# Gate rows in two buffers and attention rows in four, two weight splits ahead of the last product, and outputs next to scores

### What does this kernel compute?

```python
h = rmsnorm(x); p = h @ w_in                      # one projection for both mixers
o_A = head_rmsnorm(gla(p_A)) * silu(gate)         # gated linear attention, 4 heads
o_B = head_rmsnorm(sigmoid(o) * mlstm(p_B))       # stabilised mLSTM, 4 heads
x = x + concat(o_A, o_B) @ w_out
x = x + (gelu(causal_conv3(h2 @ w_g)) * (h2 @ w_u)) @ w_d      # h2 = rmsnorm(x)
y = rmsnorm(x)                                    # and all final states
```

### What does the change do?

In front, the gate rows get two buffers. `("load", 0)` loads those of steps 0 and 1, and each later `("load", s)` those of step s+1. In the list, `("out", s)` moves behind one more projection unit, so that `("score", s+1)` follows it at once. The order of the units, the loads and the splits is as it was.

In back, the attention rows get four buffers (`OG`), and the transfers of rows 2 and 3 move into the opening sequence. At the end, the last product of `a` and the splits `ffn 0` and `ffn 1` move ahead of the last products of `b`.

```diff
-    for s, n in enumerate((3, 3, 2, 2, 3, 2, 2, 3, 3)):
+    for s, n in enumerate((4, 4, 3, 3, 4, 3, 3, 4, 3)):
...
         if s + 1 < RT:
-            order += rest[:1] + [("score", s + 1)]
-            rest = rest[1:]
+            order += [("score", s + 1)]
...
+            def load_gate(s):
+                sp.dma_start(grin[:, s % 2, :], a["pN"][2, GLA_STEPS[s]]).then_inc(gr_loaded[s % 2], 16)
...
-                    if 0 <= s < RT:
-                        sp.dma_start(grin, a["pN"][2, GLA_STEPS[s]]).then_inc(g["gr_loaded"], 16)
+                    if s == 0:
+                        load_gate(0)
+                    if 0 <= s and s + 1 < RT:
+                        load_gate(s + 1)
...
-                dve.wait_ge(g["gr_loaded"], 16 * (s + 1))
+                dve.wait_ge(gr_loaded[s % 2], 16 * (s // 2 + 1))
...
+OG = 4
...
-    order += [("b", RT - 2, 1), ("turn_b", RT - 1)] + take(len(dense)) + [("b", RT - 1, 0), ("b", RT - 1, 1)]
-    order += [("ffn", m) for m in range(FFN_EARLY)]
+    order += take(len(dense)) + [("b", RT - 2, 1), ("turn_b", RT - 1)]
+    order += [("ffn", m) for m in range(FFN_EARLY - 1)] + [("b", RT - 1, 0), ("b", RT - 1, 1), ("ffn", FFN_EARLY - 1)]
...
-        ogin, hm = sb("og_in", [P, 2, 512]), sb("hidden", [P, 2, 512])
+        ogin, hm = sb("og_in", [P, OG, 512]), sb("hidden", [P, 2, 512])
...
+            load_x(1)
+            load_og(2)
             sp.wait_ge(g["ones_set"], 1)
             load_step(0)
             sp.dma_start(parity[:, :], a["const"][:, C_PARITY:C_PARITY + 2]).then_inc(g["parity_in"], 16)
-            load_x(1)
             load_piece(0)
+            load_og(3)
+            load_x(2)
             load_step(1)
             load_piece(1)
+            load_x(3)
             for x in order:
-                if x[0] == "turn_a" and x[1] + 2 < RT:
+                if x[0] == "turn_a" and x[1] + OG < RT:
                     wait_filled(sp, x)
-                    load_og(x[1] + 2)
-                    load_x(x[1] + 2)
+                    load_og(x[1] + OG)
+                    load_x(x[1] + OG)
```

More of the change, by code:

```diff
@@ L386, in front @@
             [P, H, P], [P, 2, 2, P], [P, 2, 2 * NB], [P, 1, 2, DV], [P, NB, 2, DV], [P, 2, NB, 2 * LB],
-            [P, 2, 6, P], [P, 2, 512], [P, 512], [P, 2, 512])
+            [P, 2, 6, P], [P, 2, 512], [P, 2, 512], [P, 2, 512])
         raw_loaded = [sem(f"raw_loaded{s}") for s in range(2)]
@@ L394, in front @@
         tin_loaded = [sem(f"tin_loaded{s}") for s in range(2)]
+        gr_loaded = [sem(f"gr_loaded{s}") for s in range(2)]
         v_loaded = [sem(f"v_loaded{s}") for s in range(2)]
@@ L397, in front @@
                  "sig_ready powered summed shifted rooted scaled turned hi_done lo_done gate_step act_step "
-                 "abs_ready ln_ready decay_ready expo_ready rows_ready dg_ready ones_ready zeroed gr_loaded state_in state_out "
+                 "abs_ready ln_ready decay_ready expo_ready rows_ready dg_ready ones_ready zeroed state_in state_out "
                  "b_ready upper_ready lower_ready lv_exp q8_ready kx_ready qb_ready qx_ready qm_ready "
@@ L1104, in take_outputs @@
                                       ring.bank(("o", s, e))[:, 0:2 * P].rearrange("p (j f) -> p j f", j=2),
-                                      heads(grin, e), ALU.mult).then_inc(taken["dve"], 1)
+                                      heads(grin[:, s % 2, :], e), ALU.mult).then_inc(taken["dve"], 1)
                 for b in range(v.NS):
@@ L1259, in back @@
         v_in = [sem(f"v_in{s}") for s in range(2)]
-        og_in = [sem(f"og_in{s}") for s in range(2)]
+        og_in = [sem(f"og_in{s}") for s in range(OG)]
         names = ("caus_in parity_in state_in state_out next_in piece_hi piece_split ones_set power_set queries_zeroed roots_step scaled_b "
@@ L1305, in load_og @@
             def load_og(s):
-                sp.dma_start(ogin[:, s % 2, :], a["pN"][2, M_STEPS[s]]).then_inc(og_in[s % 2], 16)
+                sp.dma_start(ogin[:, s % OG, :], a["pN"][2, M_STEPS[s]]).then_inc(og_in[s % OG], 16)
             def load_x(s):
@@ L1534, in updates, with turn @@
                         mm.then_inc(g["filled"], 1)
-            def turn(x, src):
+            def turn(x, src, n):
                 s = x[1]
                 if x[0] == "turn_a":
-                    pe.wait_ge(og_in[s % 2], 16 * (s // 2 + 1))
+                    pe.wait_ge(og_in[s % OG], 16 * (s // OG + 1))
                 else:
@@ L1543, in turn @@
                 for h in range(H):
-                    mm = pe.transpose(out[:, h * P:(h + 1) * P], src[:, s % 2, h * P:(h + 1) * P], ident)
+                    mm = pe.transpose(out[:, h * P:(h + 1) * P], src[:, s % n, h * P:(h + 1) * P], ident)
                 mm.then_inc(g["filled"], 1)
@@ L1570, in _ @@
                 elif name == "turn_a":
-                    turn(x, ogin)
+                    turn(x, ogin, OG)
                 elif name == "turn_b":
-                    turn(x, hm)
+                    turn(x, hm, 2)
                 elif name == "a":
```

### Where does the old version spend its time?

How to read it: one execution, slowest core, us unless ns; L and a number is a source line. 1 busy time by engine, 2 the same in 40 slices (tenths; PEclk the granted TensorE clock), 3 DMA queues, 4 the chain that set the end, 5 groups by cost and what they waited for, 6 DMA issues and landing times.

```text
span 1577.1 us, 21442 instructions
## 1 busy us (share of the span) xinstructions
PE 1476.8 (94%) x8278; PEld 1347.6 (85%) x8278; DVE 596.1 (38%) x1165; ACT 405.8 (26%) x852; POOL 466.2 (30%) x436
## 2 busy tenths in 40 slices
PE   5999999988899588995999999999999999999997
PEld 5988878878888467875989898999999999989896
DVE  6352122445351144442442424333333334242426
ACT  5221232222222113333412121312121212212123
POOL 3310433346442133433323132314131313222220
PEclk9999999988989699996999999999999999999999
DMA  5321532322322844412111110111010101011003
GB/s 195 111 72 47 191 110 73 125 92 78 131 68 79 281 136 153 122 35 66 51 44 41 40 53 27 53 40 53 28 65 27 53 27 53 27 53 36 30 14 125
DMA packets 69244, 122.37 MB, mean 78 GB/s; under 512 B 5536, under 2 KB 41008, under 8 KB 68672
## 3 DMA queue, kind: packets, MB, share of 16 engines
q1 hardware_dynamic: 69184, 121.54, 23.0%
HBM read 92.93 MB, written 28.59 MB: 77 GB/s over the span
## 4 chain that ended last, share of the span: by engine, by line
PE 53%; DVE 1%; POOL 0%; issue 0%; ACT 0%; POOLq 0%
PE bank L93 17%; PE bank L95 17%; PE bank L94 17%; PE bank L1851 1%; DVE x L1959 0%; DVE x L1940 0%; POOL f_diag L1749 0%; ACT w_raw L1835 0%; DVE f_inv L1952 0%; DVE f_ss L1950 0%; ACT f_rstd L1827 0%; POOLq L1745 0%; POOLq L1747 0%; POOLq L88 0%
## 5 line engine op out<-in xcount | busy, mean ns | idle before, releaser
L93 PE MATMUL bank<-f_h2T_hi,w_hi 128*128 128x384 f32 x1056 | 353.2, 335 | 0.1
L95 PE MATMUL bank<-f_h2T_hi,w_lo 128*128 128x384 f32 x1056 | 352.9, 334 | 0.0
L94 PE MATMUL bank<-f_h2T_lo,w_hi 128*128 128x384 f32 x1056 | 352.8, 334 | 0.0
L1764 POOL TENSOR_TENSOR f_a_lo<-f_gate_conv,f_a_hi 128x384 fp32r<-128x384 f32 x66 | 67.1, 1016 | 574.4 <-ACT f_a_hi L1813 574.4
L93 PEld LDWEIGHTS bank<-f_h2T_hi,w_hi 128*128 128x128 f32 x1056 | 198.2, 188 | 0.7 <-issue 0.4
L94 PEld LDWEIGHTS bank<-f_h2T_lo,w_hi 128*128 128x128 f32 x1056 | 198.2, 188 | 0.4
L95 PEld LDWEIGHTS bank<-f_h2T_hi,w_lo 128*128 128x128 f32 x1056 | 198.2, 188 | 0.0
L1940 DVE TENSOR_TENSOR x<-bank,x 128x512 f32<-128x512 f32 x198 | 136.9, 692 | 126.1 <-PE bank L95 126.1
L93 PE MATMUL bank<-w_hi,f_a_hi 128*128 128x512 f32 x396 | 154.4, 390 | 0.4 <-DVE x L1940 0.2
L95 PE MATMUL bank<-w_hi,f_a_lo 128*128 128x512 f32 x396 | 154.3, 390 | 0.0
L94 PE MATMUL bank<-w_lo,f_a_hi 128*128 128x512 f32 x396 | 154.3, 390 | 0.0
(11 more groups left out here) (220 smaller groups left out, 2211.4 us busy)
## 6 DMA issues: line engine op xcount, KB each, us to landing
w_raw<-in_w SPq DMA_DIRECT2D x82, 512.0 KB, 3.5
f_raw<-in_w SPq DMA_DIRECT2D x21, 512.0 KB, 3.4
scratch_pN<-p_n_out SPq DMA_DIRECT2D x36, 256.0 KB, 2.0
scratch_pT<-p_t_out SPq DMA_DIRECT2D x36, 192.0 KB, 1.9
p_arena<-in_x SPq DMA_DIRECT2D x9, 512.0 KB, 7.6
p_arena<-scratch_pN SPq DMA_DIRECT2D x18, 256.0 KB, 4.8
x<-in_x SPq DMA_DIRECT2D x9, 512.0 KB, 5.7
m_t_in<-scratch_pT SPq DMA_DIRECT2D x9, 512.0 KB, 7.4
```

The costliest lines, as they stand in the source:

```text
L93: pe.matmul(out, stat[0], mov[0], start=start, stop=False)
L94: pe.matmul(out, stat[0], mov[1], start=False, stop=False)
L95: return pe.matmul(out, stat[1], mov[0], start=False, stop=stop)
L1764: pool.tensor_tensor(a_lo[:, q, s], gc[:, n % 2, :], a_hi[:, q, s].bitcast(F32), ALU.subtract).then_inc(a_split, 1)
```

### How long did it take before?

| what | us |
|---|---|
| median of 3 runs | 1578.93 |
| the three runs | 1577.9 to 1580.72 |
| the profiled execution | 1578.84 |
| its span | 1577.1 |
| TensorE busy in it | 1476.8 (94%) |
| VectorE, GpSimd, ScalarE busy | 596.1, 466.2, 405.8 |
| front, back, ffn in the span (by their first transfers) | 0 to 515, 515 to 726, 726 to 1577 |

### Faster or slower?

Faster: a run takes 3.0% less time than it did.

The changed kernel takes 1530.36 us (median of 4 runs, 1527.73 to 1537.0), the kernel before beside it 1579.54 (4 runs, 1577.9 to 1580.72): a ratio of 0.9696, 95% interval 0.9662 to 0.9729. That is 49.2 us less, and within 0.4 us of the forecast. The profiled execution took 1527.73, its span is 1525.9.

A forecast was written before the change was run, and what follows sets the result against it. TensorE, busy 94% of the span, was taken as the bound, losing time only in waits and at its lower clock. From 1578.84 us, 36.5, 9 and 3.3 were taken off, giving 1530.0; range 1521 to 1553.

The forecast's parts named there:

- Part 1: Front: gate rows a step ahead and outputs next to the score save 36.5 us (32 to 40), waits plus clock.
- Part 2: Beginning of back: the third attention row's 11.9 us wait goes and the streams' `num` starts earlier; 9 us (4 to 12).
- Part 3: End of back: a new 3.0 us wait, but splits leave the chain to ffn; 3.3 us saved (1 to 6).
- The cover: Front: outputs are taken about 2.5 us before the next score's diagonal products need them, at full clock.
- scores at clock 0.50 stand behind no wait: Front: sign that the forecast is wrong as a whole, slow scores with no wait ahead of them.
- Rival 3: Front: clock falls in long stretches of short matmuls, eight pairs cost 35 us; 1565 us, chance 0.05.
- just about hidden: Beginning of back: the 2 MB state lands between 549.5 and 553.7, wanted by the streams' `num` at 553.0.
- the 1.7 us for the clock: End of back: loss allowed because the clock may fall for some 3.4 us behind the 3 us wait.
- Rival 1: Front: the wait moves to the diagonal products, half of the front gain stays; 1548 us, chance 0.17.
- Rival 2: Beginning of back: transfers bound, state or second piece 9 us late, `num` starts where it did; 1539 us, chance 0.12.
- rival 4: Front: cover breaks at all eight steps, slower than before, 56 us on top of the forecast; 1586 us, chance 0.02.
- rival 5: Front: gate rows land late even a step ahead, so front gives nothing; 1566 us, chance 0.02.

The follow-up runs named there:

- last `a`: Changed kernel with the last product of `a` back behind the last turned row, both splits still early: 1527.89 us, ratio 0.9682 to the kernel before.
- late splits: Changed kernel with the splits of two weight pieces moved behind the streams' `num` in back: 1530.85 us, ratio 0.9699 to the kernel before.
- early state: Changed kernel with the 2 MB state's transfer issued ahead of two attention rows and two x rows: 1532.03 us, ratio 0.9688 to the kernel before.
- both: Changed kernel with the two splits behind the streams' `num` and the 2 MB state issued earlier: 1527.0 us, ratio 0.9663 to the kernel before.

### Why was the prediction right, and where it wasn't?

By parts, 48.8 us were forecast. The profiled execution shows 34.2 + 10.7 + 5.2 = 50.1, and 1.1 more in stretches that no part names. Part 1 came out 2.3 short, parts 2 and 3 came out 1.7 and 1.9 over: the errors cancel in part. The same kernel's medians in two sets of runs are 1530.36 and 1535.44. So the mechanism and the sizes hold to a few us, and that the median met the forecast within 0.4 is luck.

**Part 1, front, 36.5 forecast, 34.2 measured** in the profiled execution (TensorE's last matmul at 475.93 instead of 510.17). Of that, 1.0 us stands before score 0, which no part of the change touches; from score 0 on it is 33.2. The waits and the clock behind them were priced rightly: with the old order and the two buffers, score 0 to the end of front is 212.84 instead of 250.17, so 37.3, which is the 17.5 of the waits and 19.8 for the clock where the sum had 19. The cover was right too. Timelines of the kernel after at the outputs of step 2, against the earlier trace rows:

```profile
344.21 0.22 ACT L698 ACTIVATION_READ_ACCUMULATOR p_arena<-bank 128x1 f32 x1
...
344.46 0.75 DVE L1108 TENSOR_TENSOR p_arena<-bank,p_arena 128x256 f32<-128x256 f32 x2 [7.26 <-ACT p_arena L698]
...
347.68 0.56 PE L832 MATMUL bank<-p_arena 64*128 64x128 f32 x6
```

The outputs are taken at 345.21 and needed at 347.68, the 2.5 us of the forecast, and DVE's idle time is now ended by the squares.

The step that failed: the sum puts nothing against the clock in the pairs of outputs and score, and takes "the unit of 4.2 us per score" "at full clock" for all eight. Behind the streams' outputs the score took 7.7 us at 0.50. The prediction had named this as its own sign of being wrong as a whole ("scores at clock 0.50 stand behind no wait"). It was met at one score of eight and cost 4.3 us, so "a score of 4.2 us at each step" is wrong, and the other seven bear out the rest. Rival 3 came true in one pair of eight. Its price per score was right (3.6 and about 0.8 behind it; measured 4.3, from 28.4 to 32.7 us), but the prediction had bound it to all eight pairs, with 0.05. The prediction itself had the reason to split it: the streams' step is the one with 137 short matmuls, and it said that "no row shows 11 us" of them. The other seven pairs have far shorter outputs. The Trainium skill, "TensorE: Matmul & The Clock Gate", section "A second HAM failure mode: psum-queue depth-cycling", expects such swings of the clock where TensorE idles for moments between groups of matmuls. The runs agree that the clock falls in busy code, but the profile resolves no idle time in it, and no run here tests that cause.

The larger miss is in what the part was made of. The prediction treats buffers and order as one. The runs separate them: the buffers give it all, and the order takes 4 us of it back. With late gate rows the order gives cover, and that was worth 20.5 us; with early ones there is nothing to cover.

**Part 2, beginning of back, 9 forecast, 10.7 measured** (10.85 up to `num`, 0.1 given back behind it). `num` came 34.8 us after the first turned row, forecast 35.2 (553.0 less 517.76). Two small misses make that up: the fourth turned row ended 18.9 us after the first one's start, forecast 18.5, and the late piece lengthened the chain behind it by 1.9 us (15.9 instead of 14.0), forecast 2.7. The term that failed is the clock's: the 1.4 us that I allowed for a slower clock behind the longer wait didn't come: the 125.66 us behind it in the kernel before are 125.78 now (126.99 in the second profile of the changed kernel, so it isn't always nothing). The second piece was late as forecast (ACT stood 3.17 us for it), the wait is 5.85 (forecast 6.5), and the state was "just about hidden", to 0.1 us. The earlier trace rows carried this chain.

**Part 3, end of back, 3.3 forecast, 5.2 measured.** The wait of 3.0 us came as 2.98, the one for `f_diag` as 12.42 (forecast 12.5): 8.0 less in the one, 2.8 more in the other (the last `b` waited 0.18 before), 5.2 net where 5.0 was forecast. The term that was wrong is the 1.7 us for the clock, applied behind that wait. In this execution it didn't fall. Eight profiled executions have this wait, and it fell in four: from the turned row of step 7 to ffn they take 34.2 to 34.4 us without a fall, 35.9 (two) and 37.0 (two) with one. So the term is 0, 1.6 or 2.7 us and not certain, 1.1 in the mean of the eight; that it was 0 in the execution compared here is chance.

Rivals 1, 2, 4 and 5 didn't occur. Rival 1 is what happens with one gate buffer. Rival 2 named the right competitor, the state, which came level with the chain instead of 9 us behind it.

### What carries over to other kernels?

An order that covers a late transfer may be worth nothing once the transfer comes early (here 20.5 us alone, and a loss of 4 on top of the buffers), so try the buffer first and price the order on top of it. Price a clock rival stretch by stretch: the one stretch of its kind that is longer than any the trace shows at full speed is the one to doubt. Where a wait names one releaser, look when the other things that the instruction needs arrive, and those that the instruction ahead of it needs: with two within 0.1 us, removing one gained 1.2 us or nothing, and removing both brought up a third.

### What did the runs show of the hardware?

- **The clock fell without a wait.** With the score right behind the streams' outputs, the score ran at 0.50 for 7.7 to 7.8 us in all seven profiled executions that have this order (the changed kernel twice, the order alone, the variants with last `a`, late splits, early state and both). The fall began in the end of the outputs (0.93 and 0.92 over 7.30 us in the windows above). With a unit of long matmuls between them the score ran at 1.00, 4.2 us, in all seven others, but in one of these, the gate buffers alone, the clock fell in the unit itself for about 3.5 us. So the outputs alone can bring it about, and what stands behind them decides how often and for how long. The shorter outputs of the other steps, with the same score behind them and no wait, were never followed by a fall. Whether the length of the stretch, the 32 rows of these matmuls or their number does it, no run tells.
- **The same wait had two outcomes.** Behind 2.98 us of standing still at the end of back the clock stayed up in four profiled executions and fell in four; the changed kernel itself did each once.
- **The spread between runs has a place.** Score 0 starts between 259.0 and 265.9 us in kernels whose code up to there is the same; the mean clock up to it is 0.98 in the earliest and 0.95 in the latest (that with both edits).
- **A transfer of 2 MB holds up what stands behind it.** Issued ahead of four others (the early state), the 2 MB landed after 10.4 us instead of 12.7, and TensorE stood 1.97 us for the attention row behind it, for which it doesn't wait in the changed kernel.
